# Two-layer mLSTM, retention and mixture-of-experts trunk on eight cores: modulation pieces spread over the first chunk steps, combine by tiles with the last norm in it

## The edit

- The modulation pieces of layer 0 that the first norm needs (0 to 3) stay in the start stage, and their transfers are issued first. The other 8 of layer 0 are computed in the first stream of half 0 of layer 0, and the 12 of layer 1 in the first stream of half 1, one piece at chosen chunk steps, with matmul and transpose in bank 3, which is the bank of the state update. Their weights lie in the space of `yT`.
- In the start stage x has four buffers and four banks, the rotary work on VectorE is issued ahead, and the x evacuations of the first eight tiles are all on ScalarE.
- The router weights are loaded before the ring's first 24 transfers. The cast of `hk` goes from GpSimd to VectorE. `weights` and `gather_rows` run inside the block loop (after the up product of blocks 5 and 8).
- The gate `g2` is laid out along rows once (`g2r`, 8 small matmuls before the block loop) and multiplied in when the down product leaves PSUM, on VectorE for both halves.
- The combine works tile by tile (128 tokens), 8 tiles gathered ahead; in layer 1 the sum of `xT` and expert rows is formed in PSUM in token order, and squared, normed and stored from there, with no `finish` stage.
- DMA semaphores are shared between buffers of one name.

```diff
+            for jg in range(4):
+                ada_load(0, jg, wa[jg][:], b_wa[jg])
...
+            for jg in range(4):
+                ada_mm(0, jg, wa[jg], b_wa[jg], 6 + jg % 2, mrow[jg % 2], b_mrow[jg % 2])
+                ada_tr(0, jg, mrow[jg % 2], b_mrow[jg % 2], 5)
...
+        def ada_load(l, jg, dst, buf, extra=()):
+            S.dma("pool", lambda h: h.dma_start(out=dst, in_=W_ADA[l, :, jg * 512:(jg + 1) * 512].rearrange("(k p) n -> p k n", p=128)),
+                  writes=[buf] + list(extra))
+        def ada_mm(l, jg, wa_, buf, bk, row, b_row):
+            def mm(h):
+                for k in range(8):
+                    ins = h.matmul(bank[bk][0:1, :], lhsT=csilb[:, k:k + 1], rhs=wa_[:, k, :], start=(k == 0), stop=(k == 7))
+                return ins
+            S.op("pe", mm, reads=[buf, b_c], writes=[pb[bk]])
+            S.op("act", lambda h: h.activation(out=row[0:1, :], in_=bank[bk][0:1, :], func=AF.Copy), writes=[pb[bk], b_row])
+        def ada_tr(l, jg, row, b_row, bk):
...
+                    ins = h.matmul(bank[bk][:, 448 + j:449 + j], lhsT=row[0:1, j * 128:(j + 1) * 128], rhs=ones32[0:1, 0:1], start=True, stop=True)
...
+                    def ada_gen():
+                        todo = [(0, jg) for jg in range(4, 12)] if hf == 0 else [(1, jg) for jg in range(12)]
+                        np_ = len(todo)
+                        at = [3 + p * 28 // (np_ - 1) for p in range(np_)]
+                        for p in range(2):
+                            ada_load(*todo[p], wav[p], b_wa[p], b_yT if p == 0 else ())
+                        yield
+                        p = 0; q = 0
+                        for i in range(33):
+                            if q < p:
+                                ada_tr(*todo[q], mrow, b_mrow, 3)
+                                if q + 2 < np_:
+                                    ada_load(*todo[q + 2], wav[q % 2], b_wa[q % 2])
+                                q += 1
+                            if p < np_ and i == at[p]:
+                                ada_mm(*todo[p], wav[p % 2], b_wa[p % 2], 3, mrow, b_mrow)
+                                p += 1
+                            yield
...
-                    run_stream([0, 1, 2, 3])
+                    run_stream([0, 1, 2, 3], ada_gen() if l == 0 else ())
...
-                        S.op("pool", lambda h: h.tensor_copy(out=hk[k % 2][:], in_=h32k[k % 2][:]),
+                        S.op("dve", lambda h: h.tensor_copy(out=hk[k % 2][:], in_=h32k[k % 2][:]),
...
-                        for q in range(4):
-                            run((weights(q), 1))
-                        gather_rows()
...
-                        if n == 0:
-                            S.op("act", lambda h: h.activation(out=ysb[b % 2][:, 0:512], in_=bank[BY[0]][:], func=AF.Copy), writes=[pb[BY[0]], b_ysb[b % 2]])
-                        else:
-                            S.op("dve", lambda h: h.tensor_copy(out=ysb[b % 2][:, 512:1024], in_=bank[BY[1]][:]), writes=[pb[BY[1]], b_ysb[b % 2]])
+                        S.op("dve", lambda h: h.tensor_tensor(out=ysb[b % 2][:, n * 512:(n + 1) * 512], in0=bank[BY[n]][:], in1=g2r[:, n * 512:(n + 1) * 512],
+                                                              op=ALU.mult), reads=[b_g2r], writes=[pb[BY[n]], b_ysb[b % 2]])
...
+                    if b == 5:
+                        run(*[(weights(q), 1) for q in range(4)])
+                    if b == 8:
+                        gather_rows()
...
+                for t in range(NY):
+                    gather(t)
+                weigh(0)
+                for t in range(16):
...
+                    if t + 1 < 16:
+                        weigh(t + 1)
+                    for hb in range(2):
+                        if l == 0:
...
+                            S.op("dve", lambda h: h.tensor_tensor(
+                                out=xT[:, hb * 4:hb * 4 + 4, tcs], in0=bank[bk + hb][:].rearrange("p (k t) -> p k t", k=4),
+                                in1=xT[:, hb * 4:hb * 4 + 4, tcs], op=ALU.add), writes=[pb[bk + hb], b_xT[t // 4]])
+                        else:
+                            def f(h):
+                                for k in range(4):
+                                    h.matmul(bank[bk + hb][:, k * 128:(k + 1) * 128], lhsT=xT[:, hb * 4 + k, tcs], rhs=ident[:], start=(k == 0), stop=False)
+                                return h.matmul(bank[bk + hb][:], lhsT=ident[:], rhs=yo[t % 4][:, hs], start=False, stop=True)
+                            S.op("pe", f, reads=[b_yo[t % 4], b_xT[t // 4], cb["ident"]], writes=[pb[bk + hb]])
+                            S.op("act", lambda h: h.activation(out=fj[hb][:], in_=bank[bk + hb][:], func=AF.Square, accum_out=ft[t % 2][:, hb:hb + 1]),
+                                 writes=[pb[bk + hb], b_fj[hb], b_ft[t % 2]])
+                    if l == 1:
...
+                        ev = S.dma("sp", lambda h: h.dma_start(out=OUT[tcs, :], in_=ob[t % 4][:]), reads=[b_ob[t % 4]], track=b_ob[t % 4])
+                    if t + NY < 16:
+                        gather(t + NY)
```

More of the change, by code:

```diff
@@ L260, in build, with mtr @@
         b_halo = [Buf("halo%d" % i) for i in range(8)]
+        csilb = sbt(st, "csilb", [128, 8], BF16); b_c = Buf("c")
+        def ada_load(l, jg, dst, buf, extra=()):
[3 more added lines that the diff above has]
+            def mm(h):
+                ins = None
+                for k in range(8):
[4 more added lines that the diff above has]
+        def ada_tr(l, jg, row, b_row, bk):
+            def mtr(h):
+                ins = None
+                for j in range(4):
+                    ins = h.matmul(bank[bk][:, 448 + j:449 + j], lhsT=row[0:1, j * 128:(j + 1) * 128], rhs=ones32[0:1, 0:1], start=True, stop=True)
+                return ins
+            S.op("pe", mtr, reads=[b_row, b_const], writes=[pb[bk]])
+            S.op("dve", lambda h: h.tensor_tensor(out=modT[:, l, jg * 4:jg * 4 + 4], in0=bank[bk][:, 448:452], in1=b_adaT[:, l * 48 + jg * 4:l * 48 + jg * 4 + 4],
+                                                  op=ALU.add), reads=[cb["b_adaT"]], writes=[pb[bk], b_mod])
+            for jq, sc_, ng_, o in ((3, scale1, n1g, 8), (9, scale2, n2g, 32)):
+                if jg == jq:
+                    S.op("dve", lambda h: h.scalar_tensor_tensor(out=sc_[:, l, :], in0=modT[:, l, o:o + 8], scalar=1.0,
+                                                                 in1=ng_[:, l * 8:(l + 1) * 8], op0=ALU.add, op1=ALU.mult),
+                         reads=[cb["n1g"], cb["n2g"]], writes=[b_mod])
+                    S.op("dve", lambda h: h.tensor_scalar(out=sc_[:, l, :], in0=sc_[:, l, :], scalar1=32.0, scalar2=None, op0=ALU.mult),
+                         writes=[b_mod])
+            if jg == 5:
+                S.op("dve", lambda h: h.tensor_scalar(out=g1h[:, l, :], in0=modT[:, l, 16:24], scalar1=0.5, scalar2=None, op0=ALU.mult),
+                     writes=[b_mod])
         def load_const(dst, src, buf):
@@ L285, in build @@
         with ExitStack() as p0:
[L286 to L303, removed]
-                    else:
[L305 to L308, removed]
+            xs = [sbt(p0, "xs%d" % i, [128, D]) for i in range(4)]
+            b_xs = [Buf("xs%d" % i) for i in range(4)]
+            wa = [sbt(p0, "wa%d" % i, [128, 8, 512], BF16) for i in range(4)]; b_wa = [Buf("wa%d" % i) for i in range(4)]
+            for jg in range(4):
+                ada_load(0, jg, wa[jg][:], b_wa[jg])
             cT = sbt(p0, "cT_s", [128, 8]); cth = sbt(p0, "cth", [128, 8]); csil = sbt(p0, "csil", [128, 8])
-            b_c = Buf("c")
-            S.dma("sp", lambda h: h.dma_start(out=cT[:], in_=CT), writes=[b_c])
+            S.dma("act", lambda h: h.dma_start(out=cT[:], in_=CT), writes=[b_c])
             S.op("act", lambda h: h.activation(out=cth[:], in_=cT[:], func=AF.Tanh, scale=0.5), reads=[b_c], writes=[b_c])
@@ L316, in build @@
                  reads=[b_c], writes=[b_c])
-            wa = [sbt(p0, "wa%d" % i, [128, 8, 512], BF16) for i in range(4)]
-            csilb = sbt(p0, "csilb", [128, 8], BF16)
             S.op("dve", lambda h: h.tensor_copy(out=csilb[:], in_=csil[:]), reads=[b_c], writes=[b_c])
[L320 to L359, removed]
@@ L380, in build, with tr @@
             wrap(ang)
+            S.op("dve", lambda h: h.tensor_scalar(out=ang2[:], in0=ang[:], scalar1=math.pi / 2, scalar2=None, op0=ALU.add), writes=[b_r])
+            wrap(ang2)
+            for t in range(16):
+                S.dma("sp", lambda h, t=t: h.dma_start(out=xs[t % 4][:], in_=X[t * 128:(t + 1) * 128, :]), writes=[b_xs[t % 4]])
+                for hb in range(2):
+                    def tr(h, t=t, hb=hb):
+                        ins = None
+                        for kk in range(4):
+                            k = hb * 4 + kk
+                            ins = h.transpose(bank[hb + 2 * (t % 2)][:, kk * 128:(kk + 1) * 128], xs[t % 4][:, k * 128:(k + 1) * 128], ident[:])
```

(70 more changed lines are left out.)

101 lines of the change are left out of this document (52 added, 49 removed).

## The program it belongs to

```python
for l in range(2):
    mod = silu(c) @ w_ada[l] + b_ada[l]                 # (B, 6*1024)
    sh1, sc1, g1, sh2, sc2, g2 = split(mod, 6)
    h = rms_norm(x, norm1_g[l]) * (1 + sc1) + sh1
    x = x + g1 * hybrid_mixer(h, positions, ...)        # mLSTM and retention, 4 heads each, chunks of 128, out-projection
    h = rms_norm(x, norm2_g[l]) * (1 + sc2) + sh2
    x = x + g2 * hier_moe(h, ...)                       # 16 experts, top-1 group, top-2 in it
return rms_norm(x, final_g)                             # per core x is 2048 x 1024 f32
```

## The kernel as it stood

| | |
|---|---|
| time, median of 3 runs | 3571.56 us (3506.45 to 3583.8) |
| time of the profiled execution | 3491.63 us |
| its span, slowest core (core 2) | 3490.1 us |
| spans of the other cores | 3435.6 to 3484.6 us |
| mean granted TensorE clock, core 2 | 0.873 |
| PE, DVE, ACT, POOL busy | 74%, 40%, 39%, 20% |
| chain of waits by engine | PE 47%, DMA 14%, issue 12%, DVE 9%, ACT 9%, SP's queue 6% |

### Profiler output for the unedited kernel

One profiled execution on the slowest core, in us unless ns is written; L12 is line 12 of the kernel. 1 busy time (PEld: TensorE's weight loads), 2 busy tenths in 40 slices (PEclk: granted clock), 3 DMA queues, 4 the chain that ended last, 5 costly groups with the idle time before them and its releaser, 6 DMA issues.

```text
span 3490.1 us, 56226 instructions; the slowest of 8 cores (3435.6 to 3490.1 us)
## 1 busy us (share of the span) xinstructions
PE 2584.2 (74%) x12824; PEld 1255.8 (36%) x13018; DVE 1391.5 (40%) x3324; ACT 1362.9 (39%) x3071; POOL 699.3 (20%) x1172
## 2 busy tenths in 40 slices
PE   3654989788898856398855889778898856398954
PEld 2332444334444311144433444334444311144433
DVE  1013545424637313333334545534637323333336
ACT  1004746425737123132323655525737123132323
POOL 0103323212323103200033322312323103100031
PEclk7676999889999977699977999999999977699985
DMA  7962888964888741358862787964878641368863
GB/s 161 145 96 68 120 116 118 133 88 67 122 122 113 105 146 49 121 171 312 293 221 77 104 121 122 128 102 67 125 118 116 102 146 49 130 198 273 300 231 122
DMA packets 186185, 481.54 MB, mean 138 GB/s; under 512 B 19600, under 2 KB 45072, under 8 KB 185488
## 3 DMA queue, kind: packets, MB, share of 16 engines
q0 software_dynamic: 116896, 268.51, 47.7%
q1 hardware_dynamic: 54000, 182.17, 15.1%
q10 hardware_dynamic: 14976, 27.27, 2.7%
HBM read 831.28 MB, written 185.60 MB: 291 GB/s over the span
## 4 chain that ended last, share of the span: by engine, by line
PE 47%; DMA 14%; issue 12%; DVE 9%; ACT 9%; SPq 6%; POOL 1%; ACTq 1%; DVEq 0%; another core or an unknown queue 0%; POOLq 0%
PE bank L1282 7%; PE bank L682 7%; PE bank L829 5%; PE bank L836 5%; PE bank L597 5%; PE bank L903 3%; DMA wa_u<-w_ada 3%; DMA wq_u<-w_br 3%; DMA ring_u<-ws 2%; SPq L1268 2%; PE bank L502 2%; PE bank L1027 2%; PE bank L628 2%; DMA xs_u<-x 2%; DMA wk_u<-w_in 1%
## 5 line engine op out<-in xcount | busy, mean ns | idle before, releaser
L682 PE MATMUL bank<-wvo_u,hT_u 128*128 128x512 bf16 x2048 | 483.3, 379 | 0.0
L1282 PE MATMUL bank<-ring_u,hTb_u 128*128 x1468 | 374.2, 394 | 61.5 <-DMA ring_u<-ws 51.9
L829 PE MATMUL bank<-ymT_u,wq_u 128*128 128x512 bf16 x992 | 259.3, 403 | 58.1 <-DMA wq_u<-w_br 54.4
L768 POOL TENSOR_TENSOR tiny_u<-tiny_u,mhalf_u 128x1 f32<-128x1 f32 x256 | 162.1, 633 | 607.4 <-DVE tiny_u L764 304.8
L682 PEld LDWEIGHTS bank<-wvo_u,hT_u 128*128 128x128 bf16 x2048 | 195.9, 98 | 221.0 <-issue 0.8
L839 ACT ACTIVATE pad_u<-bank 128x512 f32<-128x512 f32 x128 | 76.4, 597 | 449.7 <-PE bank L836 449.7
L836 PE MATMUL bank<-hT_u,wk_u 128*128 128x512 bf16 x1008 | 244.0, 384 | 2.6 <-DMA wk_u<-w_in 1.7
L1282 PEld LDWEIGHTS bank<-ring_u,hTb_u 128*128 128x128 bf16 x1504 | 146.6, 100 | 237.4 <-issue 113.3
L1300 ACT ACTIVATE hTb_u<-bank 128x1024 bf16<-128x1024 bf16 x94 | 96.3, 1024 | 325.0 <-PE bank L1297 325.0
L1381 POOL DMA_INDIRECT yg_u<-yd,gidx_u x64 | 64.5, 1008 | 729.9 <-DMA yd<-ysb_u 704.0
L1282 PE MATMUL bank<-ring_u,heT_u 128*128 x724 | 176.2, 379 | 8.1 <-ACT tht_u L1314 3.6
(11 more groups left out here) (252 smaller groups left out, 4760.1 us busy)
## 6 DMA issues: line engine op xcount, KB each, us to landing
ring_u<-ws SPq DMA_DIRECT2D x612, 512.0 KB, 16.5
ws<-w_exp POOLq DMA_DIRECT2D x192, 512.0 KB, 10.4
yd<-ysb_u SPq DMA_DIRECT2D x94, 512.0 KB, 4.6
wvo_u<-w_in POOLq DMA_DIRECT2D x64, 512.0 KB, 9.9
wa_u<-w_ada POOLq DMA_DIRECT2D x24, 1024.0 KB, 22.4
wk_u<-w_in POOLq DMA_DIRECT2D x96, 256.0 KB, 6.4
hblk_u<-hs ACTq DMA_DIRECT2D x88, 256.0 KB, 4.2
xs_u<-x SPq DMA_DIRECT2D x16, 512.0 KB, 4.6
```

The source lines that it names most:

```text
L682: ins = h.matmul(bank[vb][:], lhsT=hT[:, k, cc], rhs=wvo[wi][:, :, k, :], start=(k == 0), stop=(k == 7))
L768: S.op("pool", lambda h: h.tensor_tensor(out=tny[:, 7:8], in0=tny[:, 4:5], in1=mhalf[:, 0:1], op=ALU.pow), reads=[b_const], writes=[b_tny])
L829: ins = h.matmul(bank[bA][:], lhsT=wq[ji][:, k, :], rhs=ymT[:, k, lc], start=(k == 0), stop=(k == 7))
L1282: ins = h.matmul(out, lhsT=lhs(i), rhs=ring[p][:].rearrange("p a n -> p (a n)")[:, bass.ds(PREG[b][1] + (i % 4) * 512, 512)], start=(first ...
```

## Timing with the edit

The edit saved 5.5% of the run time.

| | before | after |
|---|---|---|
| time, median of 4 runs each | 3542.9 us (3506.45 to 3583.8) | 3341.65 us (3307.75 to 3413.16) |
| span of the profiled execution, slowest core | 3490.1 us | 3320.0 us |
| spans of the other cores | 3435.6 to 3484.6 us | 3284.4 to 3319.2 us |
| mean granted TensorE clock, slowest core | 0.873 | 0.900 |
| PE, DVE, ACT, POOL busy | 74%, 40%, 39%, 20% | 79%, 43%, 40%, 20% |

Faster: the ratio is 0.945, 95% interval 0.9389 to 0.9511. Runs in which one die was held at a lower clock are left out of the ratio but not out of the medians, which is why the ratio is not quite the quotient of the medians.

A forecast was written before the change was run, and what follows sets the result against it. It took a bare serial start of 290 us as the main removable time, with TensorE already busy in the streams. Terms -185 + 100 - 30 - 35 + 10 - 40 - 10 = -190 us, from 3571.56 to about 3375; predicted 3370, range 3280 to 3440 us.

The forecast's parts named there:

- The mixer was to begin at about 105 us: Start stage: the bare 290 us shrinks as x, transfers and rotary work overlap; 185 us less.
- The 20 pieces were to come back in the streams: Layer 0's streams: 20 moved modulation pieces cost an estimated 4 us each, 80 us, plus 20 us of waiting.
- the waiting: Layer 0's streams: mixer weights sometimes wait behind a modulation piece's transfer, 20 us more.
- Lengthened by TensorE's work the streams nearly hold them: Layer 0's streams: 150 us of piece transfers nearly fit, a stream having 30 us free before TensorE's work lengthens it.
- The early router weights: Router stage: loading its weights before the ring's transfers gives back 15 us a layer, 30 us.
- the cast and the small operations: Weights and gather indices leave a serial stretch and the cast leaves GpSimd: an estimated 35 us less in both layers.
- g2r: The g2 gate laid out along rows before the block loop: costs 5 us a layer, 10 us in the sum.
- The fused last norm: End of layer 1: the bare 53 us norm behind the combine leaves only its last tile, 40 us less.
- the combine of layer 0, adding after one tile: Layer 0's combine starts adding after one tile: 10 us less.
- the forecast's other side: Pieces sharing one queue hold up streams 8 us and more each, 160 us or more; combine stays gather-bound; 3520 us.
- the last two terms: End of the sum: 40 us less from the fused last norm, 10 us less from layer 0's combine.
- the "and more": Other side's wording: each piece holds up stream and bank by a whole 8 us and more, giving back 160 us or more.

## Review

### Why the prediction was right

The forecast was 3370 us, with 3280 to 3440 us as the range and faster as good as certain; 3341.65 us was measured. The main cause of the measured outcome: the bare start stage shrank by 195.5 us, from 288.2 to 92.6 us, because 20 of 24 modulation pieces left it and the x transfers, the rotary work and the first pieces' transfers now run beside each other. The pieces cost 124.6 of those 195.5 us where they went, so that 70.9 us are left of it. The router stages give 69.6 us more, and the stages behind the block loops 39.6 us, of which the loops themselves take 14.3 us back. The stage times locate all of this; that each share belongs to its edit was not tried with the edit alone.

How the start's 195.5 us split can be estimated from the kernel before: the transfers of the 20 pieces took 0.90 of a stretch of 168 us, 151 us, and the rest, 44 us, is about the bare 40 us of rotary work. By this estimate moving the pieces brought 26 us net (151 less 124.6), and the overlap in the start brought more, 44 us.

- The mixer was to begin at about 105 us, 185 us less: it began at 92.6 us on the median core, 195.5 us less. The mechanism held. The chain of waits of the kernel after shows what sets the start now (start, us, what):

```profile
10.48 20.49 DMA xs_u<-x
...
32.36 9.81 DMA xs_u<-x
...
44.40 10.33 DMA xs_u<-x
...
56.99 7.03 DMA xs_u<-x
...
67.80 1.81 ACT sinS_u L391
69.69 1.92 ACT cosT_u L392
...
75.44 3.27 PE bank L283 x8
```

  x transfers to 64 us, then two sines, then the four pieces one after the other. The rotary work on VectorE, which had a bare 40 us, is nowhere in the chain.

- The 20 pieces were to come back in the streams at 4 us each of TensorE's time, with 20 us for weights that wait behind them, 100 us: it was 117.5 us in the streams and 7.1 us in the branch projection behind the first. TensorE's part was sized well, 3.5 to 4.0 us a piece. The term that was too small is the waiting, 20 us forecast against 44 us of new idle time in the streams and 7 us behind them. The prediction itself had the numbers: 7.5 us of transfer a piece and 30 us free in a stream. It took 7.5 us from 0.90 of 168 us over 20 pieces. Its step "Lengthened by TensorE's work the streams nearly hold them" fails when done for each stream. The first one had 0.94 of 132 us taken, 124 us; 8 pieces at 7.5 us make 184 us, more than the 164 us that TensorE's added work gives (132.2 and 31.6), and 178.7 us were measured. For the second, 0.79 of 134 us, 106 us, and 90 us make 196 us against 176 us (133.4 and 42.5), and 204.4 us were measured. The engines of the transfers were full in both (shares of 1.04 and 1.05), so that the length lies near the sum of the transfers, 5 us below it and 8 us above, and not near TensorE's. Layer 1's first streams, the same code without pieces, kept their length (131.6 and 132.4 us before, 131.4 and 132.9 us after), so the added time belongs to the pieces. By the shares a piece's transfer took 7.6 us in the first stream and 9.2 us in the second; why it took more there is open.

- How this looks from the waiting transfers. The DMA part of the page over the first stream, kernel before and then kernel after (queue, then issues with the median us to landing):

```profile
q0 software_dynamic: 6040, 16.21, 93.1%
...
ws<-w_exp POOLq DMA_DIRECT2D x19, 512.0 KB, 11.1
wvo_u<-w_in POOLq DMA_DIRECT2D x8, 512.0 KB, 11.7
```

```profile
q0 software_dynamic: 14034, 23.40, 104.0%
...
ws<-w_exp POOLq DMA_DIRECT2D x19, 512.0 KB, 34.1
yT_u<-w_ada POOLq DMA_DIRECT2D x7, 1024.0 KB, 33.3
wvo_u<-w_in POOLq DMA_DIRECT2D x8, 512.0 KB, 31.0
```

  The experts' transfers and the mixer's own, on the same queue, now land about three times as late as before. The pieces have two buffers, and a transfer is issued only when a matmul has freed one. From that issue to the moment when TensorE wants the weights lie not quite two distances of pieces: the transfer issued at 201.58 us landed 36.7 us later, while TensorE had come to its piece after 28.9 us and stood for 8.14 us. The median landing of 33.3 us is longer than such a time, and three of the eight pieces waited. In the second stream pieces follow each other sooner, 24.9 us was the median landing, and six of twelve waited. All of these transfers change f32 to bf16 on the way, by the kernel's types. The Trainium skill, "DMA: Bandwidth & Descriptors", section "SWDGE vs HWDGE vs iDMA", has it that a cast during a transfer is for transfers issued from GpSimd alone, so that they can't simply be spread over another engine's queue; both traces have every such transfer on GpSimd's queue, and no run tried another.

- A wait of this kind costs a little more than itself. Around one of them, in the stream of half 0 (timeline of TensorE, then three stretches):

```profile
238.59 3.57 PE L283 MATMUL bank<-yT_u,csilb_u 128*1 128x512 bf16 x8 [8.14 <-DMA yT_u<-w_ada]
...
258.56 1.89 PE L283 MATMUL bank<-yT_u,csilb_u 128*1 128x512 bf16 x8
```

```profile
219.00:226.00 7.00, 6.63 (x40) 3.34 (x38) 3.65 (x12) 4.65 (x14) 2.21 (x4) 1.00 1.06 128
226.00:238.00 12.00, 3.31 (x19) 1.62 (x19) 3.52 (x12) 5.12 (x13) 4.56 (x9) 0.89 1.08 144
238.00:243.00 5.00, 4.42 (x13) 1.31 (x14) 0.00 (x0) 0.59 (x1) 0.00 (x0) 0.59 1.02 110
```

  The piece after an idle 8.14 us takes 3.57 us at a granted clock of 0.59 of full, mostly the lower level, 1.2 GHz; the one without a wait 1.89 us at the upper, 2.4 GHz. That is 1.7 us for such a wait, and the mean granted clock of the two streams fell from 0.99 and 0.97 to 0.92 and 0.90. The Trainium skill, "TensorE: Matmul & The Clock Gate", section "Wait — 56ns, not 53.3ns?", gives 426.7 and 215.7 ns between matmuls of 512 columns at the two levels; the trace agrees roughly, with 446 and 236 ns here (3.57 and 1.89 us over 8).

- The early router weights were to give 15 us a layer, the cast and the small operations 35 us in both layers, less 10 us for g2r, 55 us: it was 69.6 us. The term for the router weights was too small: the first router matmul came 26 us earlier in each layer where 15 were taken. The wait of 30.7 us stood in the trace, and taking half of it had no row behind it. The loads of this stage show what it was made of, layer 0, kernel before:

```profile
L945 SPq DMA_DIRECT2D ring_u<-ws x24: 352/681/3734, 1239.7 to 1263.5; - x24
L977 SPq DMA_DIRECT2D wr_s_u<-wr x1: 1071/1071/1071, 1265.4 to 1265.4; - x1
...
DMA to landing us min/median/max: 15.1/15.1/15.1
```

  and kernel after:

```profile
L985 SPq DMA_DIRECT2D wr_s_u<-wr x1: 333/333/333, 1178.8 to 1178.8; - x1
...
DMA to landing us min/median/max: 3.4/3.4/3.4
```

  Before, SyncE came to the load of `wr` only after 24 transfers of the ring, 24.8 us behind the stage's first norm matmul (1240.6 us), and it landed 15.1 us later, among them: at 1280.5 us, and the router's matmul began at 1280.6 us. After, it was issued 0.9 us before the first norm matmul (1179.7 us) and landed in 3.4 us. What is left before the router's first matmul, 13.9 us, ends with a wait for ScalarE. The cast and the small operations together, g2r already in, gave 13 us in layer 0 where 12.5 us were forecast.

- The fused last norm was to give 40 us and the combine of layer 0, adding after one tile, 10 us. From the last matmul of the block loop the gain is 30.5 us at the end and 9.1 us in layer 0: 39.6 of 50 us. But the sum put the block loops at nothing, and they became 8.4 and 5.9 us longer. Why is open in the main: VectorE's work in the loop of layer 0 grew from 116 to 150 us, with both halves of the gated down product on it, and TensorE waited 5.4 us there for VectorE's `heT_u` where it waited 1.6 us before. In layer 0's combine the gathers hold the first two thirds (kernel after):

```profile
1706.00:1720.00 14.00, 7.76 (x32) 6.27 (x32) 8.55 (x10) 4.59 (x4) 11.30 (x11) 0.50 0.98 323
1720.00:1740.00 20.00, 7.76 (x32) 6.28 (x32) 8.23 (x10) 5.74 (x5) 15.75 (x15) 0.50 1.01 358
1740.00:1768.00 28.00, 15.52 (x64) 12.55 (x64) 22.63 (x28) 7.57 (x8) 0.26 (x3) 0.50 0.26 104
```

  The DMA engines are full to 1740 us and busy for 7 us more (0.26 of 28 us), and from about 1744 us the last tiles run at VectorE's 2.6 us a tile. So finer tiles let TensorE start sooner, but the gathers still set most of this stage, as the forecast's other side had it.

- In layer 1 the last norm's work was not left out, only laid beside the gathers, and TensorE and VectorE now carry both: the last stage comes to run at about 4.5 us a tile, and the chain passes in turn through weighing on VectorE, five matmuls for each half, the square and the scaling. The chain's shares by line, the last stage, kernel after:

```profile
by line: issue 20.0%; PE bank L1468 17.8%; PE bank L1469 14.6%; DVE yo_u L1436 12.1%; DVE ob_u L1480 6.3%; DMA yg_u<-yd,gidx_u 6.0%; ACT fj_u L1471 4.8%; POOL ft_u L1477 3.3%; DMA yd<-ysb_u 2.7%; DVE ft_u L1475 1.3%; ACT yo_u L1434 1.1%; DV
```

  and its costliest groups:

```profile
L1468 PE MATMUL bank<-ident_u,xT_u 128*128 128x128 f32 x256 | 37.6, 293 | 29.0 <-DVE yo_u L1436 18.2 <-issue 6.2 <-DVE ft_u L1475 4.7
...
L1469 PE MATMUL bank<-yo_u,ident_u 128*128 128x512 f32 x64 | 34.8, 626 | 0.0
...
L1480 DVE SCALAR_TENSOR_TENSOR ob_u<-bank,ft_u,fing_s_u 128x512 f32<-128x512 f32 x32 | 24.0, 750 | 15.5 <-POOL ft_u L1477 12.9 <-issue 0.9
L1436 DVE SCALAR_TENSOR_TENSOR yo_u<-yg_u,rst_u,yo_u 128x1024 f32<-128x1024 f32 x16 | 20.4, 1276 | 16.1 <-ACT yo_u L1434 16.1
```

  TensorE is busy for 64.08 us of the last 88 us, at a granted clock of 0.91, where it was busy for 52.65 us of the 111 us of combine and last norm before, at 0.61. Fusing let go of the transposes of the expert rows and of the pass over `xT` on VectorE, but put the f32 sum through TensorE. The tiles keep their 4.5 us after the last gather was issued at 3278.66 us (a tile's `pow` on GpSimd begins at 3285.56, 3290.48, 3294.47 and 3299.39 us), while the DMA share falls from 0.99 (3260 to 3280 us) to 0.83 (3280 to 3300 us), so the gathers don't set this pace. That the f32 matmuls do is read from the chain and was not tested.

- The strongest way to the other side was that pieces hold up their streams by 8 us or more each, 160 us or more in all, with the combine bound by its gathers, and 3520 us. They held them up by 5.8 and 5.9 us, where the forecast had 5 us: about a third of the way, through the mechanism it named. By its own figures this way came to about 3490 us (60 us more for the pieces, 50 us without the last two terms), so 3520 us needs the "and more".

- The forecast's own sum was not carried through: 3571.56 us less 190 us is 3382 us, not 3375 us, and 3370 us was forecast.

- The sizes were off both ways: 25 us too hopeful on the streams, 10 us on the stages behind the loops and 14 us on the loops; 10 us too careful on the start and 15 us on the router. Together the terms come to -166 us in the traces, and with the stages that no term had (+9 us) to -157 us, against -190 us forecast; the spans shortened by 159 us on the median core and by 170 us on the slowest. The medians of the timed runs moved by 201 us and the ratio of 0.945 is worth 193 us of 3506.45 us, so the total looks closer to the forecast than its terms were. That is luck in part: the terms' errors cancel in part, and the executions before spread over 77 us.

### What to carry to other kernels

Work that is moved out of a bare stage comes back at the dearest of its resources where it lands. Take the sum for every resource and every stage by itself, its own transfers and the moved ones, before taking engine time as the price. A small transfer that is issued behind large ones waits for their issue and lands among them: here the router's first matmul came 26 us earlier in each layer once its 80 KB were issued ahead of the ring. A stage that is folded into another brings its work along: here folding in a bare stage of 53 us gave back 30.5 us together with the earlier start of the combine. And when a stage is measured from its first instruction, check that the change has not moved that instruction: here it hid 9 us of gain in each layer, and as much loss in the loop before it in layer 0.

### What was not expected of the hardware

- The casting transfers of GpSimd's queue moved 133 to 135 GB/s with the DMA engines wholly busy, as in the modulation stretch before (125 GB/s at 0.90). The stretch from 0 to 91 us, with x on SyncE's queue beside them, moved 177 GB/s at 0.76, and the last stage 263 GB/s at 0.79. An estimate from two of these rows, 128 against 333 GB/s at a full share (133 over 1.04 and 263 over 0.79): a byte that lands as bf16 from f32 keeps the engines busy about two and a half times as long as one of the last stage's gathers and stores. It has two bytes read for each that lands, and the sizes of the pieces differ too; no run isolated it.
- With that queue full, a transfer of 512 KB landed 34.1 us after its issue where 11.1 us was the median before, though the bytes moved per us had risen by only 7% (124 to 133 GB/s).
- 80 KB on SyncE's queue took 3.4 us to land when issued ahead of 24 transfers of 512 KB, and 15.1 us when issued behind them, where those themselves took 16.3 us (median).
